# Memory attention with values times output weights once per head, the sample cache read in pairs, and 28 cache blocks copied ahead to a bf16 scratch

## The edit

The memory values are made transposed (`mvT`), and for each head they are multiplied by the output weights once (`pe_mem_out`, 256 x 2048 a head, copied to bf16 by ScalarE). The transposed probabilities then multiply this product (`pe_pv_tile`); heads 2 and 3 are summed in one accumulation. The values step `pe_attn_values` is gone; only the samples still go through the output weights (`pe_xo_sample`). There are 36 steps in place of 56, and the output weights of a head are loaded in a new order. Cache blocks are worked on two at a time, on all four 32-row strips. 28 of the 64 cache blocks (keys of heads 1, 2 and 3, and four value blocks of head 3) are copied at the start of the kernel from f32 to a bf16 scratch in memory, and read from there later. Not shown: the second cache function, changed like the first; the memory values' loop, now four 128-row tiles of 256 columns; the moved buffers and the ScalarE and VectorE sides.

```diff
-PHASES = (("xq", 1), ("xo", 0), ("xq", 2), ("xo", 1), ("xq", 3), ("xo", 2), ("xo", 3))
-NSTEP = 8 * len(PHASES)
-ATTN_AT = (0, 2, 4, 6, 9, 13, 17, 21, 25, 29, 33, 37, 40, 42, 44, 46)
-CACHE_AT = ((), (0,), (1,), (2, 3), (4,), (5,), (6, 7))
+STEPS = ([(("xq", 1, u), (), ((0, u),)) for u in range(8)]
+         + [(("xq", h + 2, u), ((h, 2 * u), (h, 2 * u + 1)) if u < 4 else (), ((h + 1, 2 * u - 8), (h + 1, 2 * u - 7)) if u >= 4 else ())
+            for h in range(2) for u in range(8)]
+         + [(None, (), ((3, 2 * u), (3, 2 * u + 1))) for u in range(4)]
+         + [(None, ((3, u),), ()) for u in range(8)])
+NSTEP = len(STEPS)
+PAIR = NSTEP - 8
+ATTN_AT = tuple(range(0, 24, 2)) + (24, 25, 26, 27)
+M_FROM = (0, 4, 8, 12, 16, 20, 24, 30, NSTEP)
+CSTEP = [(m, s - M_FROM[m]) for m in range(8) for s in range(M_FROM[m], M_FROM[m + 1])]
+CASTS = list(range(16, 24)) + list(range(32, 40)) + list(range(48, 60))
+NCAST = len(CASTS)
+SAMPLE_AT = {9: 0, 17: 1, 25: 2}
+
+
+def pairs_at(m, off):
+
+    return {1: (0,), 2: (1,), 3: (2, 3)}.get(off, ()) if M_FROM[m + 1] - M_FROM[m] == 4 else (off - 1,) if 1 <= off <= 4 else ()
...
+    k.cast = nc.dram_tensor("cast", [NCAST, 128, 2048], BF16, kind="Internal").ap()
...
-    for what, hd in PHASES:
-        if what == "xq":
-            xq_blocks(hd)
-        else:
-            k.wxo.append([w.down(k.w_xo, hd, i) for i in range(2)])
+    for h in range(4):
+        if h < 3:
+            xq_blocks(h + 1)
+        k.wxo.append([w.down(k.w_xo, h, i) for i in range(2)])
...
+def mem_out(k, h):
+
+    return k.mvo_oo if h < 3 else k.mvo_last
+
+
+def pe_mem_out(k, pe, h, w, held):
 
     S, W = k.S, k.W
+    nt, cb = divmod(w, 4)
+    b = 4 + w % 2
     for j in k.wxo[h]:
         pe.wait_ge(*W.landed(j))
-    if u < 8:
-        pe.wait_ge(*S["a_oT"].at(4 * h + u // 2, 1))
-    else:
-        pe.wait_ge(*S["a_sT"].at(h))
+    sig, event = held[b]
+    pe.wait_ge(*S[sig].at(*event))
+    held[b] = ("a_b", (h, w))
+    wo = W.tile(k.wxo[h][cb // 2])
+    for kc in range(4):
+        ins = pe.matmul(psf(k, b), k.mvT[:, 4 * h + kc, 128 * nt:128 * nt + 128], wo[:, kc, 512 * (cb % 2):512 * (cb % 2) + 512], start=kc == 0, stop=kc == 3)
+    ins.then_inc(*S["p_b"].tick(h, w))
+
+
+def pe_pv_tile(k, pe, h, u, held):
+
+    S = k.S
+    heads = (h,) if h < 3 else (2, 3)
+    pe.wait_ge(*S["a_pT"].at(4 * h + u // 2))
+    pe.wait_ge(*S["a_b"].at(h, 7))
     for cb in range(4):
         b = xo_bank(h, u, cb)
         sig, event = held[b]
         pe.wait_ge(*S[sig].at(*event))
         held[b] = ("v_xo", (h, u, cb))
+        for hd in heads:
+            for nt in range(2):
+                ins = pe.matmul(psf(k, b), k.qo[hd % 2][:, 2 + nt, 128 * u:128 * u + 128], mem_out(k, hd)[:, nt, 512 * cb:512 * cb + 512],
+                                start=hd == heads[0] and nt == 0, stop=hd == heads[-1] and nt == 1)
+        ins.then_inc(*S["p_xo"].tick(h, u, cb))
+
+
+def pe_xo_sample(k, pe, h, held):
+
+    S, W = k.S, k.W
+    for j in k.wxo[h]:
+        pe.wait_ge(*W.landed(j))
+    pe.wait_ge(*S["a_sT"].at(h))
+    for cb in range(4):
+        b = xo_bank(h, 8, cb)
+        sig, event = held[b]
+        pe.wait_ge(*S[sig].at(*event))
+        held[b] = ("v_xo", (h, 8, cb))
         w = W.tile(k.wxo[h][cb // 2])
         for kc in range(4):
-            ins = pe.matmul(psf(k, b), k.qo[h % 2][:, kc, 128 * u:128 * u + 128], w[:, kc, 512 * (cb % 2):512 * (cb % 2) + 512],
-                            start=kc == 0, stop=kc == 3)
-        ins.then_inc(*S["p_xo"].tick(h, u, cb))
+            ins = pe.matmul(psf(k, b), k.osT[:, kc, :], w[:, kc, 512 * (cb % 2):512 * (cb % 2) + 512], start=kc == 0, stop=kc == 3)
+        ins.then_inc(*S["p_xo"].tick(h, 8, cb))
     for j in k.wxo[h]:
-        k.used[j] = ("p_xo", (h, u, 3))
+        k.used[j] = ("p_xo", (h, 8, 3))
...
-def pe_attn_values(k, pe, i, e2):
-    S = k.S
-    hd = i // 4
-    pe.wait_ge(*S["a_pT"].at(i))
-    if e2 == 1:
-        pe.wait_ge(*S["a_oT"].at(i, 0))
-    elif i > 0:
-        pe.wait_ge(*S["a_oT"].at(i - 1, 1))
-    for k_ in range(2):
-        e0 = 512 * hd + 128 * (2 * e2 + k_)
-        for nt in range(2):
-            ins = pe.matmul(psf(k, 5, 256, 256 * k_), k.mvb[:, nt, e0:e0 + 128], k.pT[:, i % 2, nt, :], start=nt == 0, stop=nt == 1)
-    ins.then_inc(*S["p_pv"].tick(i, e2))
...
+def pe_cache_keys(k, pe, hd, p):
+
+    S = k.S
+    n = 16 * hd + 2 * p
+    kt = [k.ring[:, (n + b) % 4, :].rearrange("p (i c n) -> p i c n", i=2, c=4) for b in range(2)]
+    for b in range(2):
+        pe.wait_ge(*S["d_c%d" % ((n + b) % 4)].at(n + b))
+    if p == 0:
         pe.wait_ge(*S["a_qx"].at(hd, 3, 1))
         if hd > 0:
             pe.wait_ge(*S["a_sT"].at(hd - 1))
     for dc in range(4):
-        for i in range(2):
-            p0 = 32 * (g0 + i)
-            ins = pe.matmul(k.PS[p0:p0 + 32, 6 + j // 2, 256 * (j % 2):256 * (j % 2) + 256], k.qo[hd % 2][:, dc, TP + p0:TP + p0 + 32],
-                            kt[:, i, dc, :], start=dc == 0, stop=dc == 3)
+        for g in range(4):
+            ins = pe.matmul(k.PS[32 * g:32 * g + 32, 6 + p // 2, 256 * (p % 2):256 * (p % 2) + 256], k.qo[hd % 2][:, dc, TP + 32 * g:TP + 32 * g + 32],
+                            kt[g // 2][:, g % 2, dc, :], start=dc == 0, stop=dc == 3)
+    ins.then_inc(*S["p_ss"].tick(hd, p))
+
+
...
-    held = {0: ("a_qx", (0, 1, 1)), 1: ("a_qx", (0, 1, 1)), 2: ("a_qx", (0, 1, 1))}
+    held = {b: ("a_qx", (0, 1, 1)) for b in (0, 1, 2, 4, 5)}
     for u in range(4, 8):
-        pe_xq_half(k, pe, 0, u, held)
-    for step in range(NSTEP):
-        what, h = PHASES[step // 8]
-        u, last = step % 8, step >= NSTEP - 8
-        m, off = divmod(step, 7)
+        pe_xq_half(k, pe, 0, u, None, held)
+    for step, (xq, pvs, outs) in enumerate(STEPS):
+        m, off = CSTEP[step]
         if off == 1 and m > 0:
             pe_cache_turn(k, pe, m - 1)
-        if step - 2 in ATTN_AT:
-            pe_attn_values(k, pe, ATTN_AT.index(step - 2), 0)
         if step - 1 in ATTN_AT:
             pe_attn_turn(k, pe, ATTN_AT.index(step - 1))
         if step in ATTN_AT:
             pe_attn_scores(k, pe, ATTN_AT.index(step))
-        if what == "xq":
-            pe_xq_half(k, pe, h, u, held)
+        if step == PAIR:
+            pe.wait_ge(*S["a_pT"].at(15))
+            held[3] = ("a_pT", (15,))
+        if xq is not None and pvs:
+            for i in range(2):
+                pe_xq_half(k, pe, xq[1], xq[2], i, held)
+                pe_pv_tile(k, pe, *pvs[i], held)
         else:
-            if h == 3 and u == 0:
-                pe.wait_ge(*S["a_ex"].at(15))
-                held[3] = ("a_ex", (15,))
-            pe_xo_tile(k, pe, h, u, held)
-        for b in CACHE_AT[off]:
-            (pe_cache_keys if m % 2 == 0 else pe_cache_values)(k, pe, m // 2, b)
-        if step - 2 in ATTN_AT:
-            pe_attn_values(k, pe, ATTN_AT.index(step - 2), 1)
-        if what == "xo" and h < 3 and u == 7:
-            pe_xo_tile(k, pe, h, 8, held)
-        if last and u >= LAG:
-            if u == LAG:
-                pe.wait_ge(*S["a_oT"].at(15, 1))
-            pe_norm(k, pe, 26 + u - LAG)
+            if xq is not None:
+                pe_xq_half(k, pe, xq[1], xq[2], None, held)
+            for h, u in pvs:
+                pe_pv_tile(k, pe, h, u, held)
+        for h, w in outs:
+            pe_mem_out(k, pe, h, w, held)
+        for p in pairs_at(m, off):
+            (pe_cache_keys if m % 2 == 0 else pe_cache_values)(k, pe, m // 2, p)
+        if step in SAMPLE_AT:
+            pe_xo_sample(k, pe, SAMPLE_AT[step], held)
+        if step >= PAIR + LAG:
+            if step == PAIR + LAG:
+                for b in (4, 5):
+                    sig, event = held[b]
+                    pe.wait_ge(*S[sig].at(*event))
+            pe_norm(k, pe, 26 + step - PAIR - LAG)
...
-        src = k.ck if i < 8 else k.cv
-        pool.dma_start(out=k.ring[:, n % 4, :], in_=src[hd, i % 8]).then_inc(*S["d_c%d" % (n % 4)].tick(n))
+        if n in CASTS:
+            src = k.cast[CASTS.index(n)]
+            pool.wait_ge(*S["d_cast"].total())
+        else:
+            src = (k.ck if i < 8 else k.cv)[hd, i % 8]
+        pool.dma_start(out=k.ring[:, n % 4, :], in_=src).then_inc(*S["d_c%d" % (n % 4)].tick(n))
+
+    def cast(m):
+        hd, i = divmod(CASTS[m], 16)
+        pool.dma_start(out=k.cast[m], in_=(k.ck if i < 8 else k.cv)[hd, i % 8]).then_inc(*S["d_cast"].tick(m))
...
-    weights(2, k.wq[0])
+    weights(2, k.wk[0])
+    for n in range(6, 16):
+        pool.wait_ge(*S["v_xn"].at(n))
+        cast(2 * n - 12)
+        cast(2 * n - 11)
+    weights(k.wk[0], k.wk[2])
+    for i in range(2):
+        weights(k.wk[2 + i], k.wk[2 + i] + 1)
+        for m in range(20 + 4 * i, 24 + 4 * i):
+            cast(m)
 
```

(174 more changed lines are left out.)

54 lines of the change are left out of this document (27 added, 27 removed).

## What the kernel has to compute

```python
x = x + mixer(x)                                  # retention and short convolution
hm = rmsnorm(mem, ln_mem_g)
mk = (hm @ w_mk).reshape(B, N, 4, 512)            # N = 256 memory tokens of a prompt
mv = (hm @ w_mv).reshape(B, N, 4, 512)

h = rmsnorm(x, ln_xa_g)                           # memory attention, 4 heads of 512
q = (h @ w_xq).reshape(B, T, 4, 512)
s = einsum('bthd,bnhd->bhtn', q, mk) * 512 ** -0.5
p = softmax(s, axis=-1)
o = einsum('bhtn,bnhd->bthd', p, mv).reshape(B, T, 2048)
x = x + o @ w_xo
# prompts use mk, mv made here; samples use the inputs cache_mem_k, cache_mem_v (256 tokens each, own per sequence)

h = rmsnorm(x, ln_ffn_g)
x = x + (silu(h @ w_gate) * (h @ w_up)) @ w_down
```

## The kernel as it stood

| what | value |
|---|---|
| median of 3 runs | 2272.62 us (2271.63 to 2445.63) |
| profiled execution, its own time | 2270.25 us |
| its span, slowest core | 2268.5 us (cores 2253.2 to 2268.5) |
| TensorE busy | 2168.2 us, 96% of the span |
| VectorE, ScalarE busy | 877.5 us (39%), 473.2 us (21%) |
| DMA, mean | 242.46 MB by the bytes landed, 107 GB/s |
| chain that ended last | PE 88%, DMA 6%, DVE 2%, issue 2%, ACT 1% |

### Its profile

One profiled execution on the slowest core, in us unless ns is written; L12 is line 12 of the kernel. 1 busy time (PEld: TensorE's weight loads), 2 busy tenths in 40 slices (PEclk: granted clock), 3 DMA queues, 4 the chain that ended last, 5 costly groups with the idle time before them and its releaser, 6 DMA issues.

```text
span 2268.5 us, 33173 instructions; the slowest of 8 cores (2253.2 to 2268.5 us)
## 1 busy us (share of the span) xinstructions
PE 2168.2 (96%) x13013; PEld 1109.8 (49%) x13264; DVE 877.5 (39%) x1323; ACT 473.2 (21%) x947; POOL 115.6 (5%) x219
## 2 busy tenths in 40 slices
PE   5999999999999999989998999999999999999998
PEld 2445555555554455544444544454444544445443
DVE  3434677752221142425374122404224042240417
ACT  2333456740000043321343000000000000000013
POOL 0000000000000000111110000000000000000000
PEclk8999999999999999999999999999999999999999
DMA  9433257878669837998982344333443334435324
GB/s 236 141 89 63 38 102 176 181 158 195 104 104 162 174 73 121 150 158 138 173 153 47 66 75 75 60 63 65 75 75 61 62 64 75 75 63 100 62 56 167
DMA packets 47398, 242.46 MB, mean 107 GB/s; under 512 B 5648, under 2 KB 8208, under 8 KB 25616
## 3 DMA queue, kind: packets, MB, share of 16 engines
q0 software_dynamic: 30960, 178.30, 47.3%
q1 hardware_dynamic: 16288, 62.03, 8.3%
HBM read 398.01 MB, written 20.59 MB: 185 GB/s over the span
## 4 chain that ended last, share of the span: by engine, by line
PE 88%; DMA 6%; DVE 2%; issue 2%; ACT 1%; DVEq 0%; SPq 0%; POOL 0%; another core or an unknown queue 0%; ACTq 0%; POOLq 0%
PE PS L342 43%; PE PS L1064 12%; PE PS L834 5%; PE PS L401 5%; PE PS L389 5%; PE PS L752 4%; PE PS L813 3%; PE PS L1037 2%; DMA RA<-cv 2%; PE PS L352 2%; DMA RX<-xs 2%; PE PS L374 1%; PE PS L682 1%; DMA RX<-xprev 1%; PE PS L668 1%
## 5 line engine op out<-in xcount | busy, mean ns | idle before, releaser
L342 PE MATMUL PS<-RH,SL 128*128 128x512 bf16 (+2 forms) x5504 | 920.0, 325 | 9.1 <-DVE RX L1605 2.0
L342 PEld LDWEIGHTS PS<-RH,SL 128*128 128x128 bf16 x5616 | 474.3, 98 | 451.5 <-issue 3.8
L1857 DVE TENSOR_TENSOR RA<-RA,PS 128x512 bf16<-128x512 f32 x132 | 65.3, 549 | 626.0 <-PE PS L342 624.2
L1064 PE MATMUL PS<-SL,RA 128*128 128x512 bf16 x1270 | 280.9, 379 | 2.2 <-DVE RA L1857 0.3
L1910 DVE TENSOR_TENSOR RX<-RX,PS 128x512 f32<-128x512 f32 x360 | 245.9, 687 | 72.5 <-PE PS L1064 52.2
L1424 ACT ACTIVATE RA<-PS 128x512 f32<-128x512 f32 x132 | 55.4, 492 | 908.0 <-PE PS L342 901.3
L1064 PEld LDWEIGHTS PS<-SL,RA 128*128 128x128 bf16 x1296 | 125.7, 98 | 154.7 <-issue 4.9
L389 PE MATMUL PS<-RH,SL 128*128 128x512 bf16 (+2 forms) x790 | 136.3, 324 | 3.0 <-DVE RA L1646 0.8
L752 PE MATMUL PS<-SL,RA 128*128 128x512 bf16 x564 | 126.2, 383 | 5.2 <-DVE RX L1744 4.4
L834 PE MATMUL PS<-SL,RA 128*128 128x512 bf16 x555 | 129.0, 385 | 1.6 <-issue 0.6
L1806 DVE TENSOR_TENSOR RX<-RX,PS 128x512 f32<-128x512 f32 x144 | 96.4, 686 | 51.8 <-PE PS L834 50.9
(11 more groups left out here) (196 smaller groups left out, 1560.9 us busy)
## 6 DMA issues: line engine op xcount, KB each, us to landing
SL<-w_in POOLq DMA_DIRECT2D x24, 1024.0 KB, 12.4
SL<-w_gate POOLq DMA_DIRECT2D x22, 1024.0 KB, 8.3
SL<-w_up POOLq DMA_DIRECT2D x22, 1024.0 KB, 8.0
SL<-w_down POOLq DMA_DIRECT2D x20, 1024.0 KB, 8.2
RA<-ck POOLq DMA_DIRECT2D x32, 512.0 KB, 10.5
RA<-cv POOLq DMA_DIRECT2D x32, 512.0 KB, 13.0
RX<-xp SPq DMA_DIRECT2D x13, 1024.0 KB, 7.6
RX<-xprev SPq DMA_DIRECT2D x8, 1024.0 KB, 18.0
```

The source lines that it names most:

```text
L342: ins = pe.matmul(psf(k, b0 + i, n), w[:, kc, 128 * c:128 * c + 128], src[:, kc, t0:t0 + n], start=kc == 0, stop=kc == KC - 1)
L1064: ins = pe.matmul(psf(k, down_bank(n)), k.hid[:, g % 2, k_, 128 * t:128 * t + 128], w[:, k_, co:co + 512], start=k_ == 0, stop=k_ == 3)
L1857: dve.tensor_tensor(out=k.hid[:, g % 2, i % 4, t0:t0 + n], in0=k.gsb[:, t0:t0 + n], in1=psf(k, bank, n), op=ALU.mult).then_inc(*S["v_hid"] ...
```

## Timing with the edit

The edit cost 2.7% of the run time.

The changed kernel takes 2337.73 us (median of 4 runs, 2324.41 to 2479.5) against 2272.12 us before. The highest run of either kernel is one in which a whole die ran slower; without it the medians are 2328.45 and 2271.63 us, and all ratios here leave such runs out. The ratio is 1.0273, 95% interval 1.0187 to 1.0359: clearly slower, by about 2.7%, though the interval reaches to just under 2%. Forecast was 1.6% faster.

What follows compares the result with a forecast made beforehand. TensorE was taken to bound the memory attention, with the DMA close behind. About 64 us of work removed less 28 us of waits leaves 36 us, giving 2236 us, range 2208 to 2268.

Steps and rivals of the forecast that it cites:

- 64 us of matmul work: Memory attention on TensorE: output projection 29 us less, values step 19.5 us gone, cache matmuls 15 us less; about 64 us.
- 28 us given back in waits: Memory attention: ring refills, late output weights and the last four softmax blocks together give back an estimated 28 us.
- 3 us for the copies: Copies ahead: allowed 3 us, as they run where the DMA share is 0.20 and TensorE never waits.
- the forecast's own prices: DMA time per MB landed: 6.0 us on the converting queue, 3.0 us on the other.
- 88: Copies ahead of the 28 cache blocks: some 88 us of DMA.
- The cache matmuls: Memory attention: 15.5 + 15.3 us take half when four strips run at once, 15 us less.
- the ring's refill: Memory attention: f32 blocks, 3.2 us each, share a ring of four, so a pair waits for its 6 us.
- the late output weights: Memory attention: a head's output weights are wanted one to three steps after their slots come free, 6.3 us a block.
- the waits around the softmax: Memory attention: the last four softmax blocks follow step by step with little matmul work to hide their chain; no separate size.
- 44 us of transfers: Memory attention's DMA: reading 28 blocks, 14.7 MB, as bf16 saves about 44 us.
- The strongest way to the other side: Ring-refill waits each short step and copies delaying the keys stage's first weights give back all 64 us: about 2290 us; slower by over 2%, 0.06.

## Looking back

### Why the prediction was wrong

The forecast was 2236 us: 64 us of matmul work taken away and 28 us given back in waits, which leaves 36. It allowed 3 us for the copies in words, but did not put them into this sum. The measured outcome, 57 us slower (2328.45 against 2271.63 us), has three causes, each taken away or lessened by itself: copies crowded against other loads, about 31 us, the main cause; a store with one staging buffer, 21 us; and waits and a lower clock in the memory attention that returned all of its gain. With the copies spread, a second buffer and a shorter wait for the output weights the kernel took 2268.19 us, 0.9965 of the time before; its memory attention was 11.5 us shorter than before, not 36.

**The 3 us for the copies (about 31 us).** The step that failed took the free DMA share of a later stretch, 0.20 in 120 to 160 us, as room for copies that are issued two with each token tile from 63 us on. The sum should have been made for one tile. TensorE takes a tile each 7.8 us (the chain before has them at 81.30, 89.10 and 96.90 us). By the forecast's own prices, 6.0 us of the DMA for each MB landed with conversion and 3.0 us without, two copies and one tile's load take about 2 x 3.2 + 3.1 = 9.5 us. In the crowded stretch they took more, some 13 us: from 80 to 160 us the slowest core's DMA was full and moved 14 copies and the bytes of 4.3 tiles, 4.4 us a copy and 4.2 us a tile. So the token loads fell behind by more each tile, the last three landed after 48 to 59 us in place of 5, and the four tiles of lead were used up. Without the copies TensorE started on the keys at 182.6 us, with one a tile and the others later at 181.7; with the copies as in the change at 214.7, on the four cores with an undisturbed clock at 211.7.

By that price the total was too low as well, 28 x 4.4 = 124 us of DMA in place of 88, but the total did not decide: spread thin, the copies cost about 1 us. With one a tile a copy took 2.9 to 4.1 us of the DMA by core (80 to 160 us). When all 28 were put into the keys stage, they cost 31 us there too, through a load of the retention state on the same queue.

The split between the queues shows how the loads lost. From 80 to 160 us on the slowest core (packets, MB, share of 16 engines):

```profile
q0 software_dynamic: 447, 7.34, 77.6%
q1 hardware_dynamic: 609, 4.46, 22.5%
```

By the sizes in the trace, 223 and 64 of these packets are of 4 bytes. The copies went in 224 packets of 32 KB, each holding an engine for 80 x 16 x 0.776 / 224 = 4.4 us, the token loads in 545 of 8 KB, each for 0.53 us. The Trainium skill, "DMA: Bandwidth & Descriptors", section "Queues, rings and completion order", says that each engine takes turns between queues packet by packet. These counts do not show such turns one for one, if the packets of the profile are those that the page means: 2.4 packets of the loads went through for each of the copies', and the loads still had only 22.5% of the engines' time.

**The memory values, thought to cost nothing (21 us).** The forecast had no term for them, because the number of columns multiplied is unchanged. Not seen was that the staging buffer is now filled by all four tiles of a group, not by the first of two. The store starts only at the end of the group, and the next group's first copy waits 6.7 to 11.1 us for it; where two groups stand on end, TensorE has nothing else to do. A second buffer alone brought the stage from 201.8 to 180.0 us.

**The 64 us of matmul work (about 37 us).** The counts were right. In the stretch from the first query matmul to the first down projection TensorE's busy time fell from 440.7 to 404.9 us on core 0, and by 37 us in the median core. Part of the difference is the clock: 0.94 of full speed against 0.98, so 404.9 x (1 - 0.94/0.98) is about 17 us, an estimate. The cache matmuls went from 31 to 21 us and not to 15, some of which is the clock again. The rest, some 5 us, is not accounted for.

**The 28 us of waits (34 to 39 us, and the clock).** The places were the right ones, though of unlike weight: on the slowest core the ring's refill took 21 us and the late output weights 13, the waits around the softmax some 6. In the same stretch TensorE's idle time rose from 31.0 to 65.0 us on core 0, and from 24.2 to 63.0 in the median core. Waiting for half of the weights was worth 15.3 us and reading every cache block in bf16 another 18.0, so with both the memory attention took 435.1 us, 31 less than before. Most of the 36 us that were forecast were thus held by when slots come free; but the run with both leaves out the copies of 36 blocks, so that they can be had is not shown. The DMA's mean rate was not what held it: its share in the stretch of core 0 fell from 0.73 to 0.61 while TensorE waited longer. Reading 28 blocks in bf16 was worth 21 us in the stage, by the run without copies, less than the 44 us of transfers that it saves.

**The strongest way to the other side, 2290 us,** named the two right things, short steps that wait for refills and copies that hold up loads, but gave them 6% and a wrong first victim: the token tiles came before the keys' weights. It had no place for the store, and the measured time lies 38 us beyond it.

What stays open: how much of the last 435.1 us is the VectorE chain ahead of the cache's transposes (4 to 9 us of waits in every version), which was not tried; and why a copy took 4.4 us of the DMA in the crowded stretch and as little as 2.9 us in a thinner one.

### What to carry to other kernels

A low mean DMA share is not room for background copies: add them to the loads of one turn of the loop they run beside, at the prices of a stretch where the DMA is full, and compare with what one turn takes. When the tiles that fill a staging buffer are cut differently, see where its store now starts and who waits for its end. Work taken out of a stage whose buffers are refilled in time only shows once the refills are earlier too; here the new waits also came with a lower granted clock, 0.94 in place of 0.98, for the work between them.

### What the hardware showed beside this

The granted clock fell with the waits: 0.53 in 340 to 360 us with the copies in the keys stage, where TensorE had been busy for 4.6 of 20 us, after 1.00 up to 320 us; 0.53 is near the lower of its two levels, 1.2 and 2.4 GHz. The Trainium skill, "TensorE: Matmul & The Clock Gate", Part 1, says that the gate follows recent activity, and these rows agree.

In the profiled execution of the changed kernel two cores of one die showed something else: a mean of 0.81, between its two levels, from 80 to 120 us and from 200 to 280 us with TensorE busy nearly all the time, so that their keys stage took 133 to 135 us in place of 123.9 (core 5):

```profile
80.00:120.00 40.00, 40.00 (x213) 19.53 (x212) 17.16 (x14) 13.15 (x20) 3.86 (x8) 0.81 1.02 154
...
240.00:280.00 40.00, 40.00 (x223) 20.05 (x221) 20.04 (x23) 12.15 (x13) 0.56 (x1) 0.81 0.93 130
```

The other two cores of that die had 0.81 in the last 70 us, and 12 to 14 us more in the FFN. Neither is in any other profiled run here (keys 123.9, FFN 912.3 us on every core within 0.3 us), and no run tells the cause. It makes the changed kernel's stage times on these cores too long, which is why cores 0 to 3 are given beside the medians above.
